# The first norm of blocks 2 and 3 reordered, its multiplication cut into five pieces, and the context's additions moved to GpSimd

## The edit

The list of each engine changes around these norms. TensorE adds block 2's first partial sum between the groups of `in_four(1)` and its second after them, block 3's between the groups of `in_four(2)`, and the context's after `in_x(0, 2)`. ScalarE takes all four squares of block 2 before the copies `mirror(1, g)`, and `x_out(1)` later. VectorE adds both halves of block 3's positions before `normalise(2)`, and folds two Fourier groups of block 2 before `normalise(3)` instead of one. `normalise` runs in five pieces (chunks 0, 1, 2-3, 4-5, 6-7) instead of two halves, and `modulate` waits for its own piece. The four additions of the context's squares move from VectorE to GpSimd.

```diff
+XN = (0, 1, 2, 4, 6, 8)
+XNK = (0, 1, 2, 2, 3, 3, 4, 4)
...
     def pe_prog(e):
-        def norm_sum(n):
+        def norm_sum(n, parts):
             w = CT if n == 4 else 512
-            parts = (0, 2) if 2 <= n < 4 else range(4)
-            if n >= 2:
+            last = 2 if 2 <= n < 4 else 3
+            if n >= 2 and parts[0] == 0:
                 e.wait_ge(a_rt, n - 1)
...
+                elif n == 4:
+                    e.wait_ge(p_tree, q + 1)
...
-                if n == 2 and g < 2:
-                    norm_sum(3 + g)
+                if n == 1 and g == 2:
+                    norm_sum(2, (0,))
+                if n == 2 and 1 <= g < 3:
+                    norm_sum(3, (2 * g - 2,))
...
         in_four(1)
+        norm_sum(2, (2,))
         in_x(0, 1)
-        norm_sum(2)
         in_four(2)
         in_x(0, 2)
+        norm_sum(4, range(4))
         in_four(3)
...
     def act_prog(e):
...
-                e.wait_ge(v_xn, 2 * n + k // 4 + 1)
+                e.wait_ge(v_xn, 5 * n + XNK[k] + 1)
...
-        x_out(0)
         squares(2, 0)
         squares(2, 1)
-        mirror(1, 0)
-        mirror(1, 1)
+        x_out(0)
         squares(2, 2)
         squares(2, 3)
-        mirror(1, 2)
-        mirror(1, 3)
-        x_out(1)
+        for g in range(4):
+            mirror(1, g)
         root(2)
         squares(3, 0)
         squares(3, 1)
         modulate(2, range(6))
         squares(3, 2)
         squares(3, 3)
+        x_out(1)
         for q in range(4):
             squares(4, q)
...
     def vec_prog(e):
...
-            rb = bass.AP(r, 0, [[512, 128], [0, 4], [1, w]])
-            for i in range(2):
-                e.tensor_tensor(out=xx[:, 4 * i:4 * i + 4, :], in0=xx[:, 4 * i:4 * i + 4, :], in1=rb,
-                                op=ALU.mult).then_inc(v_xn, 1)
+            for i in range(5):
+                k0, k1 = XN[i], XN[i + 1]
+                rb = bass.AP(r, 0, [[512, 128], [0, k1 - k0], [1, w]])
+                e.tensor_tensor(out=xx[:, k0:k1, :], in0=xx[:, k0:k1, :], in1=rb, op=ALU.mult).then_inc(v_xn, 1)
...
         add_pos(3, 0)
+        add_pos(3, 1)
         normalise(2)
-        add_pos(3, 1)
         modulate(2, (6, 7))
         reduce(3)
-        reduce(4)
         fold(2, 0)
+        fold(2, 1)
         normalise(3)
         modulate(3, (6, 7))
-        for g in range(1, 4):
-            fold(2, g)
+        fold(2, 2)
+        fold(2, 3)
         normalise(4)
...
     def pool_prog(e):
...
+        for q in range(4):
+            e.wait_ge(a_sq, 17 + q)
+            e.tensor_tensor(out=redc[:, q, :], in0=sq[q % 2][:, 0, 0:CT], in1=sq[q % 2][:, 1, 0:CT],
+                            op=ALU.add).then_inc(p_tree, 1)
         load_x(1)
         e.wait_ge(pe_sum, 16)
```

More of the change, by code:

```diff
@@ L221, in build_program @@
     pe_mod, v_mod, v_hv = sem("pe_mod"), sem("v_mod"), sem("v_hv")
-    v_hm = sem("v_hm")
+    v_hm, p_tree = sem("v_hm"), sem("p_tree")
     v_add, a_sq, v_tree, v_red, pe_sum, a_rt, a_rs, v_xn, a_h = (
@@ L368, in norm_sum @@
                 rhs = redc[:, q, :] if n == 4 else red[q][:]
-                ins = e.matmul(banks[6 + n % 2][:, 0:w], lhsT=ones[:], rhs=rhs, start=q == 0, stop=q == parts[-1])
+                ins = e.matmul(banks[6 + n % 2][:, 0:w], lhsT=ones[:], rhs=rhs, start=q == 0, stop=q == last)
                 ins.then_inc(pe_sum, 1)
@@ L608, in pe_prog @@
         e.wait_ge(v_ones, 1)
-        norm_sum(0)
-        norm_sum(1)
+        norm_sum(0, range(4))
+        norm_sum(1, range(4))
         e.wait_ge(a_pre, 1)
@@ L732, in squares @@
                 e.wait_ge(v_add, 2 * n + q // 2 + 1)
-            if 4 * n + q >= 2:
+            if n == 4 and q >= 2:
+                e.wait_ge(p_tree, q - 1)
+            elif 4 * n + q >= 2:
                 e.wait_ge(v_tree, 4 * n + q - 1)
@@ L740, in root @@
             if n >= 2:
-                e.wait_ge(v_xn, 2 * (n - 1))
+                e.wait_ge(v_xn, 5 * (n - 1))
             e.activation(out=rs[n % 2][:, 0:w], in_=banks[6 + n % 2][:, 0:w], func=AF.Ln, scale=1.0 / D,
@@ L1022, in tree @@
         def tree(n, q):
-            w = CT if n == 4 else 512
             e.wait_ge(a_sq, 4 * n + q + 1)
-            if 0 < n < 4 and q == 0:
+            if n > 0 and q == 0:
                 e.wait_ge(pe_sum, SUMS[n])
-            out = redc[:, q, :] if n == 4 else red[q][:]
-            e.tensor_tensor(out=out, in0=sq[q % 2][:, 0, 0:w], in1=sq[q % 2][:, 1, 0:w],
+            e.tensor_tensor(out=red[q][:], in0=sq[q % 2][:, 0, :], in1=sq[q % 2][:, 1, :],
                             op=ALU.add).then_inc(v_tree, 1)
@@ L1033, in reduce @@
                 tree(n, q)
-                if 2 <= n < 4 and q % 2 == 1:
+                if n >= 2 and q % 2 == 1:
                     e.wait_ge(v_tree, 4 * n + q + 1)
@@ L1039, in modulate @@
             e.wait_ge(v_hv, 2)
-            e.wait_ge(v_xn, 2 * n + 2)
+            e.wait_ge(v_xn, 5 * n + 5)
             for k in ks:
```

## What the kernel has to compute

```python
def rms_norm(x, g):
    xf = x.astype(jnp.float32)
    y = xf * lax.rsqrt(jnp.mean(xf * xf, axis=-1, keepdims=True) + EPS)
    return (y * g.astype(jnp.float32)).astype(x.dtype)
...
    x = x + grid_pos_embed(n_lat, x.dtype)[None]
...
        h_lat = modulate(rms_norm(x, g_mix[i]), sh1, sc1)
        h_ctx = modulate(rms_norm(ctx, g_mix[i]), sh1c, sc1c)
        ux_l, uy_l, uf_l, ug_l = split_in_cols(h_lat @ w_in[i])
        ux_c = h_ctx @ w_in[i][:, :LRU_WIDTH]
        # then conv, gates and scans of the RG-LRU branch, the Fourier branch,
        # merge, output projection, and a squared-ReLU MLP with a second norm
```

## Where the time went without the edit

| | |
|---|---|
| time, median of 3 runs | 1089.4 us (1089.39 to 1090.36) |
| profiled execution, its own time | 1089.77 us |
| its span, slowest core (4) | 1088.2 us |
| TensorE busy | 996.0 us, 92% |
| VectorE busy | 537.7 us, 49% |
| ScalarE busy | 496.2 us, 46% |
| GpSimd busy | 161.0 us, 15% |
| granted TensorE clock, mean | 0.969 |
| 59 to 71 us: TensorE busy, clock | 12.00 of 12.00 us, 1.00 |
| 71 to 87 us: TensorE busy, clock | 8.66 of 16.00 us, 0.63 |
| 87 to 106 us: TensorE busy, clock | 19.00 of 19.00 us, 0.95 |

### Its profile

The page is one execution under the profiler, slowest core; times in us unless marked ns, Lnnn a source line. Parts: engine busy times, 40 slices in busy tenths (PEclk is TensorE's granted clock), DMA queues, the critical chain, the costliest instruction groups (busy, mean ns, idle before and its releaser), DMA issues.

```text
span 1088.2 us, 14329 instructions; the slowest of 8 cores (1081.0 to 1088.2 us)
## 1 busy us (share of the span) xinstructions
PE 996.0 (92%) x4892; PEld 449.4 (41%) x4892; DVE 537.7 (49%) x688; ACT 496.2 (46%) x672; POOL 161.0 (15%) x162
## 2 busy tenths in 40 slices
PE   2579998999999888797999999999999999999995
PEld 0234443444444333343444444444444444444442
DVE  5478635677888685555538752124212421233113
ACT  3366654988898897612444453103310331023101
POOL 4100200333553210107062001000000000000000
PEclk9588999999999999898999999999999999999998
DMA  9964202445545322295152999911020102001201
GB/s 222 176 188 155 40 5 36 71 75 74 74 61 85 45 36 38 43 193 197 40 193 39 208 211 149 204 42 78 1 78 1 49 30 78 1 12 66 79 1 77
DMA packets 21495, 93.81 MB, mean 86 GB/s; under 512 B 2481, under 2 KB 5169, under 8 KB 13874
## 3 DMA queue, kind: packets, MB, share of 16 engines
q0 software_dynamic: 12960, 45.09, 26.5%
q1 hardware_dynamic: 8466, 47.81, 12.3%
HBM read 121.20 MB, written 16.78 MB: 127 GB/s over the span
## 4 chain that ended last, share of the span: by engine, by line
PE 76%; DMA 7%; DVE 7%; issue 5%; ACT 2%; POOL 1%; DVEq 0%; SPq 0%; ACTq 0%; POOLq 0%
PE bank L597 20%; PE bank L582 20%; PE bank L503 5%; PE bank L557 4%; PE bank L484 4%; PE bank L406 4%; PE bank L527 3%; DMA wma<-wma 3%; PE bank L389 3%; PE bank L469 3%; DMA xp<-x 2%; PE bank L418 2%; PE bank L492 2%; PE bank L544 1%; PE bank L451 1%
## 5 line engine op out<-in xcount | busy, mean ns | idle before, releaser
L582 PE MATMUL bank<-hT,w_s 128*128 128x512 bf16 x1024 | 222.3, 379 | 0.0
L597 PE MATMUL bank<-hid,w_s 128*128 128x512 bf16 x1024 | 221.7, 379 | 0.0
L582 PEld LDWEIGHTS bank<-hT,w_s 128*128 128x128 bf16 x1024 | 100.2, 98 | 122.1 <-issue 2.3
L597 PEld LDWEIGHTS bank<-hid,w_s 128*128 128x128 bf16 x1024 | 100.2, 98 | 120.8
L868 ACT ACTIVATE hid<-bank 128x512 bf16<-128x512 f32 x128 | 76.3, 596 | 133.4 <-PE bank L582 133.3
L1201 DVE TENSOR_TENSOR hid<-hid 128x512 bf16<-128x512 bf16 x128 | 53.6, 425 | 141.7 <-ACT hid L868 141.7
L1405 POOL TENSOR_SCALAR dg<-identf_s,vecs 128x128 bf16<-128x128 f32 x32 | 70.8, 2223 | 28.4 <-PE bank L418 28.4
L557 PE MATMUL bank<-mg,wout_s 128*128 128x512 bf16 x256 | 59.1, 388 | 10.3 <-DVE xp L1176 9.1
L484 PE MATMUL bank<-hT,wg_s 128*128 128x512 bf16 x256 | 61.5, 386 | 5.5 <-ACT g2b L818 3.9
L527 PE MATMUL bank<-hT,wg_s 128*128 128x512 bf16 x256 | 59.2, 392 | 5.9 <-ACT g L834 5.9
L406 PE MATMUL bank<-hT,wx 128*128 128x512 bf16 x256 | 57.5, 379 | 0.0
(11 more groups left out here) (153 smaller groups left out, 1246.4 us busy)
## 6 DMA issues: line engine op xcount, KB each, us to landing
w_s<-w POOLq DMA_DIRECT2D x16, 1024.0 KB, 28.4
xb<-x SPq DMA_DIRECT2D x8, 1024.0 KB, 12.2
wmb_s<-wmb POOLq DMA_DIRECT2D x16, 512.0 KB, 7.4
xp<-x SPq DMA_DIRECT2D x8, 1024.0 KB, 9.0
x_scr<-xp SPq DMA_DIRECT2D x8, 1024.0 KB, 9.8
wma<-wma POOLq DMA_DIRECT2D x4, 1024.0 KB, 20.8
x2a<-x_scr SPq DMA_DIRECT2D x4, 1024.0 KB, 5.2
x2b<-x_scr SPq DMA_DIRECT2D x4, 1024.0 KB, 8.1
```

The source lines that it names most:

```text
L582: ins = e.matmul(banks[W1B[i % 4]][:], lhsT=w1[:, ff, k, :], rhs=hT[:, b, k, :], start=k == 0, stop=k == 7)
L597: ins = e.matmul(banks[W2B[i % 3]][:], lhsT=w2[:, j, f, :], rhs=hid[:, f, :], start=f == 0, stop=f == 31)
```

## Forecast, written ahead of the run

TensorE was taken to bound the kernel but starve between 71.2 and about 87 us; the context's projection was to come 5.6 us earlier, with VectorE's folds perhaps keeping a microsecond, giving 1083.7 us, range 1080.8 to 1086.8.

## On the chip

Change in run time: -0.48%.

The kernel after takes 1083.95 us (median of 5 runs, 1083.44 to 1084.47), before 1089.4 us (median of 5 runs). The ratio is 0.9952 with a 95% interval of 0.9941 to 0.9963, so it is faster by about 5.4 us.

What follows compares the result with a forecast made beforehand.

Steps and rivals of the forecast that it cites:

- the context's projection comes 5.6 us earlier: Behind block 3, the context's projection starts near 99.5 us instead of 105.1; everything behind it moves along.
- Block 2's first group: On TensorE, block 2's first Fourier group was to end near 77.3 us instead of about 80.8.
- The half clock, put at 2.6 us for the next group and sum: On TensorE behind block 2's first group, the next group and sum lose about 2.6 us at half clock.
- The 7.8 us: How much earlier the context's projection would start without the clock's loss, against 5.6 us with it.
- Block 3's multiplication near 86.5 us: In block 3, the multiplication starts near 86.5 us and holds the block's first group until about 92.5 us.
- The sums of block 3 behind further groups: Instead of stalling until 87 us, TensorE has three groups and one projection, about 7 us, while block 3's norm is formed.
- The first chunk after one eighth of the multiplication: In block 2's norm, the first chunk is ready after one eighth of 4.49 us instead of after half.
- The position sum ahead: Block 3's position sum of 2.29 us goes ahead of block 2's multiplication, where VectorE waited 2.25 us anyway.
- block 2's sums inside block 1's groups: Block 2's sums get to TensorE some 2 us earlier, inside block 1's groups.
- The context's additions on GpSimd: The context's additions, on GpSimd, end before TensorE asks for them; no size given.
- The forecast's way to a slower kernel: Finer gaps keep TensorE at half clock through blocks 2 and 3, doubling 16.5 us of work against 8 won: 1098 us.

## Review

### Why the prediction was right

The forecast was 1083.7 us, and 1083.95 was measured. The main cause of the outcome is the one forecast: TensorE starved between block 1 and block 3, and with the norms of blocks 2 and 3 reordered and made available in pieces it loses 5.05 us less there. From the first head's first projection to the context's projection the eight cores took 46.15 us on average before and 41.10 us after, with the same matmuls in it; from the first sequence DFT to the end they took 955.43 and 955.74 us.

The forecast's points of time are those of the slowest core before, core 4. The slowest core after, core 2, began its first Fourier group 1.06 us earlier; where the two are compared, 1.06 us are added.

- **The forecast that the context's projection comes 5.6 us earlier, and that everything behind it moves along.** It started 56.03 us after the first Fourier group on the slowest core before and 50.62 us after it now, 5.4 us less, and on the mean of eight cores only 0.3 us were lost behind it. That the whole time was met within 0.3 us is in part luck: 0.5 of the 5.4 us lie ahead of the first projection, where the new order moves nothing but the pieces of blocks 0 and 1, and the terms below miss by up to 0.9 us, in both directions.
- **Block 2's first group, forecast to end near 77.3 us instead of about 80.8.** It ended at 77.13 us, 78.2 on the forecast's scale. Before, it ended at 81.25 us (it started at 76.25 and took 5.00), not at 80.8. So 3.1 us were won where 3.5 were forecast; 0.6 us of the delay are the half clock, which reached into the end of this group.
- **The half clock, put at 2.6 us for the next group and sum.** The cost was there, somewhat smaller. TensorE ran at 0.50 from about 73 to 80 us on core 2, so that the second group of block 2 took about 3.4 us instead of 1.9, and the end of the first another 0.6 us: 2.1 us in all. The sum behind the second group ran at full clock again. The 7.8 us that the forecast gives for a kernel without this loss is not the sum of its 5.6 and 2.6, and no run shows it.
- **Block 3's multiplication near 86.5 us, its first group until about 92.5.** The multiplication started at 85.52 us, which is 86.6 on the forecast's scale, and the group ended at 91.92, which is 93.0.
- **The sums of block 3 behind further groups.** With them and the context's sums put back behind the first and the second group of block 2, block 3's first group started 3.1 us later: TensorE waited again and did the sums at half clock, 2.04 us each instead of 1.02. In block 3's groups 1.2 us came back. The stretch was 1.89 us longer and the kernel took 1086.4 us.
- **The first chunk after one eighth of the multiplication.** This was the largest part. With the multiplication in two halves again, the stretch was 2.87 us longer and the kernel took 1086.5 us. The forecast had placed its worth in block 2; in that run 1.24 us were lost up to block 3's first group and 1.63 us behind its start, where ScalarE waited 2.56 us for the first half, against 0.96 for the first piece. Five of the eight cores lost 2.0 to 2.3 us. The other three lost about 4: two fell to half clock once more in block 3's groups, and on the third block 2's data came late, which halves hide less well than pieces.
- **The position sum ahead, and block 2's sums inside block 1's groups.** Put back one at a time, they cost 1.40 and 1.02 us of the stretch. Of the 1.40, five cores show some 0.9; on two others the half clock lasted longer. In the other run block 2 began 1.73 us later and 0.7 of it were made up, because the clock came back in the middle of its second group instead of at its end.
- **The context's additions on GpSimd, forecast as off the path.** With them on VectorE the stretch was 0.33 us longer, no more than single cores differ by.
- **The forecast's way to a slower kernel, a half clock through blocks 2 and 3.** It didn't come: the clock was 1.00 from 83 us on. It isn't empty, though: with the multiplication in halves two of the eight cores fell to 0.50 again from 93 to 96 us, in block 3's groups.

The parts don't add up: undone singly they cost 2.87 + 1.89 + 1.40 + 1.02 + 0.33 = 7.51 us of a gain of 5.05, and the five pieces put alone into the old kernel shortened the stretch by only 0.22 us. In the old order block 2's first group ended with the two chunks behind the position sum: with the pieces alone it began 0.77 us earlier and ended 0.20 us later. Block 3's norm was covered by the groups that came after the wait. Only once the wait for block 3's sums is gone does block 3's multiplication become what TensorE waits for, and the pieces pay; with the sums put back, block 3's groups ran without a gap again.

### What to carry to other kernels

When the busiest engine starves in one stretch, follow the chain there operation by operation and count from one landmark to the next on all cores; that told a few tenths of a microsecond apart where whole times could not. Look at the cores one by one as well: in three of the runs above the mean mixes cores that lost one wait with cores that also stayed longer at half clock. Cut a step into pieces where its consumer takes it piece by piece and nothing else holds that consumer, and expect the worth of such a cut to change with the rest of the order: it was at most 0.2 us in the old order and 2.9 us in the new one. Ahead of a wait on another engine, put work that would otherwise stand behind it, as the position sum does here.

### What the runs showed that I had not expected

GpSimd's four diagonal multiplications (128x128) for one head's convolution took 2.33 us at 111 us on core 0 before, where VectorE had little to do, but 11.15 us beside VectorE's long operations later, with single ones from 0.59 to 5.30 us. In one later head they took 7.94 or 7.95 us, and that was the head in which VectorE paused 0.53 to 0.54 us instead of 0.17 between two operations: the first of five such heads in the kernel before, the third in the kernel after, the fifth in the old kernel with the pieces alone and in the new one with the context's additions on VectorE, and none in the new one with the multiplication in halves. It was the same on all eight cores, and it changed with VectorE's list of instructions, not with GpSimd's.

The fourth multiplication makes the difference (core 0, fifth head). Before, it started at 352.23 us, behind a VectorE operation of 351.95, and took 3.80 us, until the VectorE operation after that one was done too. In the old kernel with the pieces alone it started at 352.61 us, ahead of VectorE's next operation at 352.70, and took 0.60 us. The Trainium skill, "SBUF — State Buffer", section "Who interferes with whom", says that a VectorE instruction with two inputs in SBUF contends with a GpSimd instruction that reads SBUF, and that the one that comes second is blocked for the other's whole length; the rows agree, as GpSimd gained 3.2 us where VectorE let go for 0.5 us.

Only in the fifth head does TensorE wait, on almost every core, for a transfer that GpSimd issues behind these multiplications. There the shorter diagonals cut the wait from a mean of 3.1 us (before, eight cores) to about 1.0 us (the pieces alone, the seven cores that wait), and with it went the half clock behind the wait: TensorE's next group took 1.89 us instead of 2.92 on core 0. So a part of a change's time, some 3 us here, can come from a place that it doesn't touch. What makes VectorE pause in one head only stays open.
